# Both halves of each transposed prompt tile scaled and shifted on ScalarE in the out projection of a decoder layer

## What was changed

For prompt tiles ACT now scales and shifts half 0 and then half 1, sixteen activations in a row instead of eight, and DVE does nothing. For the sample tile DVE still does both halves. PE waits for ACT on both halves of a prompt tile.

```diff
--- before.py
+++ after.py
@@ -770,8 +770,8 @@
                     j, c = item
                     r = slot("gu", j)[:].rearrange("p (w k c) -> p w k c", w=2, c=128)
                     for t in range(3 * c, 3 * c + 3):
-                        pe.wait_ge(dve_done, ("uT2", t, 0))
-                        pe.wait_ge(dve_done if t == 8 else act_done, ("uT2", t, 1))
+                        for half in range(2):
+                            pe.wait_ge(dve_done if t == 8 else act_done, ("uT2", t, half))
                     for w in range(2):
                         u = ("gu", j, c, w)
                         group(ps[take(u)][:, 0:384].rearrange("p (t c) -> p t c", t=3),
@@ -950,12 +950,13 @@
                 t = TILES[p]
                 if t == 8:
                     return
-                u = ("T1", p, 1)
-                pv = psum(u)[:].bitcast(BF16).rearrange("p (k c) -> p k c", c=128)
-                for k8 in range(8):
-                    kc = 8 + k8
-                    act.go(e.activation(out=mergedT[:, t, kc, :], in_=pv[:, k8, :], func=AF.Identity, bias=mod2[:, 0, kc, 0:1], scale=mod2[:, 1, kc, 0:1]), ("free", u))
-                act_done.note(("uT2", t, 1))
+                for half in range(2):
+                    u = ("T1", p, half)
+                    pv = psum(u)[:].bitcast(BF16).rearrange("p (k c) -> p k c", c=128)
+                    for k8 in range(8):
+                        kc = 8 * half + k8
+                        act.go(e.activation(out=mergedT[:, t, kc, :], in_=pv[:, k8, :], func=AF.Identity, bias=mod2[:, 0, kc, 0:1], scale=mod2[:, 1, kc, 0:1]), ("free", u))
+                    act_done.note(("uT2", t, half))
 
             for p in range(11):
                 if 1 <= p < 10:
@@ -1254,20 +1255,18 @@
 
             def turned1(p):
                 t = TILES[p]
-                for half in range(2 if t == 8 else 1):
+                if t < 8:
+                    return
+                for half in range(2):
                     u = ("T1", p, half)
                     pv = psum(u)[:].bitcast(BF16).rearrange("p (k c) -> p k c", c=128)
                     for k8 in range(8):
                         kc = half * 8 + k8
-                        if t < 8:
-                            dve.go(e.tensor_scalar(out=mergedT[:, t, kc, :], in0=pv[:, k8, :], scalar1=mod2[:, 1, kc, 0:1], scalar2=mod2[:, 0, kc, 0:1],
-                                                   op0=ALU.mult, op1=ALU.add), ("free", u))
-                        else:
-                            v = tB[:, 256:384].rearrange("p (t s) -> p t s", s=16)
-                            dve.step(e.tensor_tensor(out=v, in0=pv[:, k8, :].rearrange("p (t s) -> p t s", s=16),
-                                                     in1=mod2[:, 1, kc, 1:17].unsqueeze(1).to_broadcast([128, 8, 16]), op=ALU.mult))
-                            dve.step(e.tensor_tensor(out=mergedT[:, t, kc, :].rearrange("p (t s) -> p t s", s=16), in0=v,
-                                                     in1=mod2[:, 0, kc, 1:17].unsqueeze(1).to_broadcast([128, 8, 16]), op=ALU.add), ("free", u))
+                        v = tB[:, 256:384].rearrange("p (t s) -> p t s", s=16)
+                        dve.step(e.tensor_tensor(out=v, in0=pv[:, k8, :].rearrange("p (t s) -> p t s", s=16),
+                                                 in1=mod2[:, 1, kc, 1:17].unsqueeze(1).to_broadcast([128, 8, 16]), op=ALU.mult))
+                        dve.step(e.tensor_tensor(out=mergedT[:, t, kc, :].rearrange("p (t s) -> p t s", s=16), in0=v,
+                                                 in1=mod2[:, 0, kc, 1:17].unsqueeze(1).to_broadcast([128, 8, 16]), op=ALU.add), ("free", u))
                     dve_done.note(("uT2", t, half))
 
             for p in range(9):
```

## The computation

```
mix = jnp.dot(merged, w_out)
x = layer_norm(ALPHA * x + g1 * mix, ln1_gain, ln1_bias)
u2 = layer_norm(x) * (1 + sc2) + sh2
h = jax.nn.silu(jnp.dot(u2, w_ffn_gate)) * jnp.dot(u2, w_ffn_up)
```

## The kernel as it stood

| what | value |
|---|---|
| time, median of 3 runs | 2298.19 us (2294.28 to 2298.66) |
| time of the profiled execution | 2294.32 us |
| its span, slowest core (core 4) | 2292.8 us |
| spans of all cores | 2264.2 to 2292.8 us |
| busy share of the span, core 4 | PE 89%, DVE 35%, ACT 19%, POOL 4% |
| 1165 to 1240 us, five stretches of 15 us | PE busy 14.52 to 14.65 us, DVE 12.72 to 12.75, ACT 9.53 in each; granted clock 1.00 |
| 1240 to 1255 us | PE busy 12.12 us, granted clock 0.89 |
| groups of eight ACT activations of L957 on the chain of waits in the out projection | start at 1166.14, 1181.27, 1196.40, 1211.52, 1226.65 and 1241.78 us |
| all of L957 (ACT, half 1) | 64 instructions, mean 464 ns each, 23.1 us busy in all |
| all of L1263 (DVE, half 0) | 64 instructions, mean 335 ns each, 16.8 us busy in all |

### One profiled run, no edit

One profiled execution on the slowest core, in us unless ns is written; L12 is line 12 of the kernel. 1 busy time (PEld: TensorE's weight loads), 2 busy tenths in 40 slices (PEclk: granted clock), 3 DMA queues, 4 the chain that ended last, 5 costly groups with the idle time before them and its releaser, 6 DMA issues.

```text
span 2292.8 us, 34212 instructions; the slowest of 8 cores (2264.2 to 2292.8 us)
## 1 busy us (share of the span) xinstructions
PE 2051.1 (89%) x14076; PEld 1208.1 (53%) x14124; DVE 809.6 (35%) x1645; ACT 436.6 (19%) x899; POOL 89.1 (4%) x171
## 2 busy tenths in 40 slices
PE   1239999469999999999989999999999999999997
PEld 1225565346666566666444566644566654466643
DVE  1341125446664512123687111134211113311178
ACT  1211010235554411111356100000000000000012
POOL 0000000000000000000000000000000000000000
PEclk9999999789999999999999999999999999999999
DMA  8996443566664345436625365523355433253432
GB/s 149 219 201 110 88 78 64 95 113 119 120 108 85 73 77 105 78 57 120 210 111 147 69 134 148 128 57 74 74 100 124 74 55 74 57 96 69 80 122 110
DMA packets 36553, 239.14 MB, mean 104 GB/s; under 512 B 4912, under 2 KB 7888, under 8 KB 8784
## 3 DMA queue, kind: packets, MB, share of 16 engines
q0 software_dynamic: 24944, 171.58, 41.3%
q1 hardware_dynamic: 11456, 65.36, 8.5%
HBM read 388.18 MB, written 25.70 MB: 181 GB/s over the span
## 4 chain that ended last, share of the span: by engine, by line
PE 78%; DVE 9%; DMA 8%; issue 3%; ACT 2%; SPq 0%; DVEq 0%; ACTq 0%; POOL 0%; POOLq 0%
PE pair L536 57%; PE pair L586 9%; DMA ring<-wa 4%; PE pair L681 4%; PE pair L757 4%; DMA modD<-rowsb 2%; DMA sink<-sinkd 1%; DVE tW L1219 1%; DVE XR L1336 1%; ACT mergedT L957 1%; DVE tmp L1327 1%; PE pair L637 1%; PE pair L684 1%; DVE Y L1200 1%; DVE XR L1221 1%
## 5 line engine op out<-in xcount | busy, mean ns | idle before, releaser
L536 PE MATMUL pair<-mergedT,ring 128*128 128x384 bf16 x4224 | 690.9, 327 | 7.0 <-ACT mergedT L957 6.0
L536 PEld LDWEIGHTS pair<-mergedT,ring 128*128 128x128 bf16 x4224 | 414.1, 98 | 283.1 <-issue 11.4
L536 PE MATMUL pair<-uT,ring 128*128 128x384 bf16 x1536 | 252.0, 326 | 0.0
L536 PE MATMUL pair<-ring,hT 128*128 128x512 bf16 x1128 | 247.4, 379 | 1.3
L586 PE MATMUL pair<-uT,ring 128*128 128x384 bf16 (+2 forms) x1247 | 215.4, 335 | 12.2 <-DVE uT L1039 7.4
L536 PEld LDWEIGHTS pair<-uT,ring 128*128 128x128 bf16 x1536 | 150.2, 98 | 99.4 <-issue 0.2
L536 PEld LDWEIGHTS pair<-ring,hT 128*128 128x128 bf16 x1152 | 112.7, 98 | 135.7
L586 PEld LDWEIGHTS pair<-uT,ring 128*128 128x128 bf16 x1248 | 122.9, 99 | 104.2 <-issue 20.9
L1297 DVE TENSOR_TENSOR hT<-pair,tA 128x384 bf16<-128x384 f32 x66 | 36.8, 557 | 305.3 <-PE pair L536 298.6
L1297 DVE TENSOR_TENSOR hT<-pair,tB 128x384 bf16<-128x384 f32 x66 | 36.7, 557 | 299.2 <-PE pair L536 299.2
L980 ACT ACTIVATE tA<-pair 128x384 f32<-128x384 f32 x66 | 32.4, 491 | 550.3 <-PE pair L536 550.3
(11 more groups left out here) (183 smaller groups left out, 1901.9 us busy)
## 6 DMA issues: line engine op xcount, KB each, us to landing
ring<-w POOLq DMA_DIRECT2D x77, 1024.0 KB, 8.9
ring<-wa POOLq DMA_DIRECT2D x48, 1024.0 KB, 11.1
ring<-wgt POOLq DMA_DIRECT2D x16, 1024.0 KB, 9.3
xs<-xin SPq DMA_DIRECT2D x10, 1024.0 KB, 14.5
XS<-xin SPq DMA_DIRECT2D x9, 1024.0 KB, 4.8
x1D<-XS SPq DMA_DIRECT2D x9, 1024.0 KB, 4.2
XR<-x1D SPq DMA_DIRECT2D x9, 1024.0 KB, 5.2
ring<-wbr POOLq DMA_DIRECT2D x8, 1024.0 KB, 8.3
```

What stands on the lines that cost most here:

```text
L536: ins = e.matmul(out, lhsT=lhsT, rhs=rhs, start=(i == 0), stop=(i == len(pairs) - 1))
```

## Forecast, written ahead of the run

A loop through PE, DVE and ACT was taken to set the pace: 17.3 us for six ACT groups, 3.3 for the last tile and 8.2 for the clock sum to 28.8 us, or 2327 us; predicted 2326 us, range 2315 to 2334.

## Timing with the edit

Slower: a run takes 1.0% more time than it did.

The changed kernel is slower: in its two undisturbed runs it took 2322.74 and 2317.54 us, against a median of 2296.24 us before. The ratio is 1.0104, with a 95% interval of 1.0074 to 1.0133, which is 24 us (0.0104 x 2296.24; the interval reaches from 17 to 31 us). The profiled execution took 2322.74 us.

The account below looks back on a forecast made before the run.

Parts of the forecast that it names:

- The loop: Out projection: PE, DVE's residual, ACT's normalized tile, ACT's eight activations, PE again; PE arrives 0.48 us before they end.
- The sixth group: The last ACT group on the chain of waits, for which the second FFN unit waits 2.88 us; doubling adds 2.88 us.
- DVE's part: Taking DVE's eight operations, 2.10 us, away gives nothing back, since the next residual waits for PE (1.50 us idle).
- The strongest way not to be slower: ACT hides its second group as DVE's freed time starts the next norm earlier; 2298 us; within 0.2% given 0.03.
- The clock's price: Half clock after PE's waits of about 3.2 us in five out-projection tiles: 1.64 us each, 8.2 us.
- The last tile's price: PE's 3.14 us wait for the last transposed tile grows by about 3.3 us, behind an ACT already late.
- the main term: Six ACT groups on the chain of waits, each 2.88 us longer: 17.3 us.

## Looking back

### Why the prediction was right

**The cause of the measured loss.** Moving the other half of each prompt tile from DVE to ACT made the kernel 1.0% slower, because ACT's scaling of a transposed tile stood on a loop: PE finishes the second half of a tile, DVE adds the residual, ACT writes the normalized tile, ACT then scales the tile before it, and only this frees the two PSUM banks that PE's next second half takes. With only ACT's group made twice as long, and DVE's half left as it was, the kernel took 1.0089 times the time of before (1.0057 to 1.0120); with the same sixteen activations moved ahead of ACT's second sum of squares, the kernel took 0.9977 times that time (0.9958 to 0.9995). So the amount of ACT's work did not decide: at this place in ACT's order the whole length of the group counts, at the other none of it did in the out projection.

**The loop was read rightly.** The prediction took from the trace that PE came only 0.48 us before ACT's group ended, so that nearly every microsecond added to the group would be added to the tile; it counted six groups at 2.88 us, 17.3 us. The slack was smaller still: the 0.48 us stand in a row whose first matmul was not recorded, PE waited 0.26 us in every tile and came about 0.1 us before the group's end. PE's waits for ACT in the out projection grew from 1.3 to 15.6 us in five tiles, some 2.8 us a tile; the group grew by 2.80 us (2.88 to 5.68). The sixth group, for which the second FFN unit waits, made that wait grow from 2.88 to 5.78 us. Together that is 17.2 us.

**DVE's part gave nothing back in the out projection, as foretold, but 1.0 us in the FFN.** With DVE's eight operations taken out and nothing put in their place the ratio was 0.9989 (0.9966 to 1.0011), and a tile of the out projection took 15.13 us as before. The prediction's step that the 2.10 us taken off DVE give nothing back was wrong at one place. Before the change PE idled 0.98 us ahead of the fourth FFN unit. DVE's half of the last tile but one stood ahead of the norm for which ACT waited, and so ACT came later to the unit's banks that PE needed:

```profile
1252.38 2.11 DVE L1263 TENSOR_SCALAR mergedT<-pair,mod 128x128 bf16<-128x128 bf16 x8 [1.90 <-PE pair L564]
...
1254.40 0.16 DVE L1230 RECIPROCAL ln<-ln 128x1 f32<-128x1 f32 x1
...
1254.85 2.10 ACT L947 ACTIVATE zt<-XS,ln 128x2048 bf16<-128x2048 f32 x1 [1.79 <-DVE ln L1253]
```

The gap is gone on all eight cores in the changed kernel and in the one with DVE's half alone taken out; it stays, 0.97 to 0.98 us on all eight, in the one with ACT's group alone made longer. The strongest way not to be slower, that DVE's free time would let the norm start earlier, failed at a step that the trace shows: DVE did start the first half's residual earlier, right behind PE, but then waited 3.75 us for ACT's sum of squares, which stood behind ACT's long group.

**The engine's speed.** "ScalarE: Activation LUTs" of the Trainium skill, section "Rules for kernel authors", advises VectorE and not ScalarE for multiply and add. The rows agree on the speed of one operation (464 ns on ACT, 335 on DVE, for 128x128), but the run with the sixteen activations moved shows that speed alone did not decide here: with ACT doing all of it PE was busy 15.00 of 15 us and ACT 12.74.

**The clock's price was the term furthest off.** The prediction charged 1.64 us of half-speed clock to each of five tiles, 8.2 us. The price of one was right: sixteen matmuls took 5.30 us instead of 3.61, 1.69 us more. But on every core only three of the five waits of 3.05 to 3.56 us were followed by it: 5.1 us. With ACT's group alone made longer it was 26 of 40, four of five on two cores. What failed is the step from "it fell after a wait of 2.88 us" to "it will fall after each such wait". With PE's wait cut to 1.26 to 1.77 us by extra transpositions none of these tiles ran at half speed, so the longer idle time brings the fall; but at some 3 us it does so only in part of the cases, and what decides in which is open. The second FFN unit, which the prediction gave no clock of its own, ran 0.8 us longer (7.00 to 7.80) behind its longer wait. "TensorE: Matmul & The Clock Gate" of the Trainium skill, section "What's actually happening", says that the point of the transition varies between runs by where in the chip's own counting the work falls. That fits a pattern that differs from core to core, but no run here shows that counting.

**The last tile's price was a little too large.** The prediction gave it 3.3 us, with ACT already late. ACT was not late: it waited for PE's transposition in both kernels, 2.57 us before and 0.31 us after the change. The wait for it grew from 3.14 to 5.50 us, 2.4 us: the group is 2.80 us longer, but it now begins with the first half and so starts 0.44 us earlier against the transposition's end.

**The sum.** Out projection: 14.3 us of waits and 3 x 1.69 = 5.1 us of clock make 19.4 us; the cores' traces show 19.1 (162.4 less 143.3). First FFN units: 2.9 us (second unit's wait) + 0.8 (its clock) - 1.0 (the gap) + 2.4 (last tile) = 5.1 us; the traces show 5.1 (1061.5 less 1056.4). Together 24 us where 28.8 were forecast: the main term was right; the clock of the five tiles was put 3.1 us too high and the last tile 0.9, the 1.0 us that DVE gave back was missed, and so were the 0.8 us of the second unit the other way. The times alone, with an interval from 17 to 31 us, could not tell 24 from 28.8. 2317.54 and 2322.74 us lie in the range of 2315 to 2334 us.

### What to carry to other kernels

Work that looks free on an engine that is 9.5 of 15 us busy is not free if, in that engine's order, it stands between a late input and the release of a buffer that the limiting engine needs: look for a wait of a few tenths of a microsecond that recurs once per tile with the same releaser, and follow the loop back. Before moving such work to another engine, ask what it waits for: here its input was there long before, and the same work placed in a gap of the same engine cost nothing in the out projection. And look beyond the loop at what the relieved engine does elsewhere: DVE's half was free in the out projection and cost 1.0 us in the FFN. Price an idle of PE with the clock behind it, but count how often the clock falls after idles of that length.

### What was not expected of the hardware

After PE idled some 3 us, the granted clock fell in part of the cases only: 24 of the 40 such waits in the changed kernel (3.05 to 3.56 us; five tiles on eight cores) were followed by matmuls at the lower of the two levels (up to 5.30 us for sixteen, against 3.61 us), three on every core, in differing order. With extra transpositions ahead of them the same waits were 1.26 to 1.77 us long, and were not followed by it in any of the 40 cases. Before the change waits of 2.86 to 2.89 us, at another place, were followed by a slow unit on all eight cores (6.75 to 7.04 us against 5.36), so the length of the wait alone does not tell which case it will be. In some rows the first matmul was not recorded, which makes the wait look some 0.2 us too long; without them the ranges are 3.05 to 3.35 us and 1.26 to 1.56 us.
